# Inverse row sums of both attentions as two wide parts from VectorE, spread by single-pass products behind the transpositions

**Profiler page.** One profiled execution on the slowest core, in us unless ns is written; L12 is line 12 of the kernel. 1 busy time (PEld: TensorE's weight loads), 2 busy tenths in 40 slices (PEclk: granted clock), 3 DMA queues, 4 the chain that ended last, 5 costly groups with the idle time before them and its releaser, 6 DMA issues.

```text
span 2389.2 us, 36221 instructions
## 1 busy us (share of the span) xinstructions
PE 2333.6 (98%) x15466; PEld 1871.5 (78%) x15466; DVE 1178.0 (49%) x1356; ACT 783.1 (33%) x1209; POOL 1127.9 (47%) x771
## 2 busy tenths in 40 slices
PE   7999999999999899999999999999999999999999
PEld 6888888667779868878888887888778887766777
DVE  7811111564295365666767666333455216755621
ACT  4233331433322121244444442010433105665521
POOL 5477763323224278577777773433652231004221
PEclk9999999999999999999999999999999999999999
DMA  5233322101100046422222234222213112101023
GB/s 203 80 106 107 106 95 64 36 27 54 53 27 24 28 162 209 137 75 80 86 91 80 88 98 176 97 98 80 53 36 115 46 52 52 26 8 30 2 71 124
DMA packets 208250, 189.83 MB, mean 79 GB/s; under 512 B 16714, under 2 KB 186929, under 8 KB 207834
## 3 DMA queue, kind: packets, MB, share of 16 engines
q1 hardware_dynamic: 208090, 187.51, 25.0%
HBM read 141.31 MB, written 45.13 MB: 78 GB/s over the span
## 4 chain that ended last, share of the span: by engine, by line
PE 89%; DVE 6%; POOL 2%; ACT 1%; issue 1%; DMA 1%; SPq 0%; DVEq 0%; POOLq 0%; ACTq 0%
PE gp L1286 8%; PE gp L1288 8%; PE gp L1287 8%; PE sm L1847 3%; PE sm L1848 3%; PE sm L1849 3%; PE gp L1847 3%; PE gp L1848 3%; PE gp L1849 3%; PE gp L1976 3%; PE gp L1432 2%; PE gp L1434 2%; PE gp L1433 2%; PE gp L1992 2%; PE sm L1464 2%; PE gp L1464 2%
## 5 line engine op out<-in xcount | busy, mean ns | idle before, releaser
L990 POOL CAST w_hi<-w_raw 128x1024 fp32r<-128x1024 f32 (+1 forms) x97 | 107.3, 1106 | 682.7 <-PE gp L1288 317.5
L992 POOL TENSOR_TENSOR w_lo<-w_raw,w_hi 128x1024 fp32r<-128x1024 f32 (+1 forms) x105 | 284.4, 2709 | 8.3 <-ACT w_hi L2427 0.5
L1286 PE MATMUL gp<-h_hi,w_hi 128*128 128x512 f32 x656 | 260.5, 397 | 0.0
L1288 PE MATMUL gp<-h_hi,w_lo 128*128 128x512 f32 x656 | 255.4, 389 | 0.0
L1287 PE MATMUL gp<-h_lo,w_hi 128*128 128x512 f32 x656 | 255.3, 389 | 0.0
L1286 PEld LDWEIGHTS gp<-h_hi,w_hi 128*128 128x128 f32 x656 | 123.2, 188 | 29.8 <-issue 4.9
L1287 PEld LDWEIGHTS gp<-h_lo,w_hi 128*128 128x128 f32 x656 | 123.2, 188 | 27.4 <-issue 2.4
L1288 PEld LDWEIGHTS gp<-h_hi,w_lo 128*128 128x128 f32 x656 | 123.1, 188 | 25.8
L1200 POOL TENSOR_TENSOR w_lo<-w_sum,w_hi 128x512 fp32r<-128x512 f32 x66 | 95.7, 1451 | 43.5 <-ACT w_hi L2486 43.5
L2893 DVE TENSOR_TENSOR_SCAN sb_run<-sb_keep,ones_row 128x128 f32<-128x128 f32 (+7 forms) x32 | 74.1, 2355 | 84.8 <-POOL sb_keep L1038 84.8
L2653 ACT ACTIVATE att_s<-att_s,small 128x896 f32<-128x896 f32 (+7 forms) x128 | 97.6, 766 | 2.4 <-DVE small L3381 2.4
(11 more groups left out here) (661 smaller groups left out, 6376.2 us busy)
## 6 DMA issues: line engine op xcount, KB each, us to landing
w_raw<-in_w_in SPq DMA_DIRECT2D x67, 512.0 KB, 3.9
gate_in<-gates_spill SPq DMA_DIRECT2D x30, 512.0 KB, 4.3
gates_spill<-gate_out SPq DMA_DIRECT2D x28, 512.0 KB, 5.9
w_raw<-in_w_up SPq DMA_DIRECT2D x22, 512.0 KB, 5.1
up_raw<-in_w_up SPq DMA_DIRECT2D x22, 512.0 KB, 5.1
g_spill<-hid SPq DMA_DIRECT2D x22, 512.0 KB, 2.6
g_stage<-g_spill SPq DMA_DIRECT2D x22, 512.0 KB, 4.3
w_raw<-in_w_down SPq DMA_DIRECT2D x22, 512.0 KB, 3.6
```

Of the source, the lines that this page charges most:

```text
L990: pool.tensor_copy(w_hi[:, t % 2, 0:n], w_raw[:, t % 2, 0:n]).then_inc(s["w_high"], 1)
L992: pool.tensor_tensor(w_lo[:, t % 2, 0:n], w_raw[:, t % 2, 0:n], w_hi[:, t % 2, 0:n].bitcast(F32), ALU.subtract).then_inc(s["w_split"], 1)
L1286: pe.matmul(o, wh, hi[:, k0 + k, c], start=(k == 0), stop=False)
L1288: mm = pe.matmul(o, wl, hi[:, k0 + k, c], start=False, stop=(k == n - 1))
```

**Starting point.**

- time, median of 3: 2390.58 us
- profiled execution: 2390.94 us, span 2389.2 us
- TensorE matmul: 2333.6 us busy, 98%
- VectorE: 1178.0 us busy, 49%
- ScalarE / GpSimd: 783.1 us, 33% / 1127.9 us, 47%
- granted TensorE clock: 0.996
- chain that ended last: 89% TensorE, 6% VectorE
- the products that spread the inverse sums (L1986): 256 records, from 1994.9 to 2286.7 us
- `reciprocal` (L3387): 32, 171 to 178 ns each
- on the chain while units 7 and 3 are apart: VectorE's scores, 2056.86 to 2059.22 us, then the scores of unit 3 on TensorE from 2059.28 us

**Task.**

```python
# first attention, one pattern (the three are then weighted by their denominators)
p = jnp.exp(s - m)
den = jnp.sum(p, axis=-1)
o = jnp.einsum('bnrhqk,bnkrhd->bnqrhd', p, vw) / den_q[..., None]
# second attention, one block of 128 queries
p = jax.nn.softmax(s, axis=-1)
o = jnp.einsum('bhqk,bkhd->bqhd', p, v)
# then, for both
mixed = jnp.concatenate([o_a * jax.nn.silu(z_a), o_b * jax.nn.silu(z_b)], axis=-1)
```

**Modification.** VectorE, having taken the reciprocal of four row sums, writes them over 64 columns each as fp32r (`root_hi`), and then what that rounding left (`root_lo`). TensorE no longer multiplies a broadcast column (fp32, 64 columns of weights for each head) by the identity, four products a pair, but a 128-column tile of both heads by an fp32r identity: two products (high and low) for each unit, also four a pair. These products move from the head of `output`, behind the scores of pair g + 2, to directly behind `turn(g)`, together with their waits for `at_o_taken` and `at_root`.

```diff
+        ident_r = at("ident_r", [P, P], FR, A0 + 68 * K)
+        root_hi = at("root_hi", [P, 2, 4, C], FR, H0 + 44 * K)
+        root_lo = at("root_lo", [P, 2, 4, C], FR, H0 + 46 * K)
...
-                def output(g):
+                def shares(g):
                     if g >= 1:
                         pe.wait_ge(s["at_o_taken"], g)
                     pe.wait_ge(s["at_root"], g + 1)
-                    for u in at_pair(g):
-                        for hh in range(2):
-                            pe.matmul(at_o_place(1, u)[C * hh:C * hh + C, :], at_small(2, u, hh).to_broadcast([P, C]),
-                                      ident[:, :], start=True, stop=True, skip_group_check=True)
+                    for n, u in enumerate(at_pair(g)):
+                        for part in (root_hi, root_lo):
+                            both = part[:, g % 2, 2 * n:2 * n + 2, :].rearrange("p h c -> p (h c)")
+                            pe.matmul(at_o_place(1, u), both, ident_r[:, :], start=(part is root_hi),
+                                      stop=(part is root_lo), skip_group_check=True)
+
+                def output(g):
                     for r, i, pieces in at_chunks(g):
...
                     turn(g)
+                    shares(g)
                     if more:
                         z(a) if apart else z(a, b)
                     output(g)
...
+                    dve.tensor_copy(ident_r[:, :], ident[:, :])
...
                 def roots(g):
                     dve.wait_ge(s["at_p"], 4 * (g + 1))
-                    dve.reciprocal(at_small_pair(2, g), at_small_pair(1, g)).then_inc(s["at_root"], 1)
+                    wait.after(dve.reciprocal(at_small_pair(2, g), at_small_pair(1, g)))
+                    wide = at_small_pair(2, g).rearrange("p (n o) -> p n o", o=1).to_broadcast([P, 4, C])
+                    wait.after(dve.tensor_copy(root_hi[:, g % 2], wide))
+                    dve.tensor_tensor(root_lo[:, g % 2], wide, root_hi[:, g % 2].bitcast(F32), ALU.subtract) \
+                        .then_inc(s["at_root"], 1)
```

**Estimate beforehand.** TensorE was taken to set the pace in both attentions. About +1.5 us per four pairs, eight times, gives 12 us, less about 1 us at the loop ends: +11 us, 2401.5 us, range 2391 to 2412.

**Effect.** Run time went up by 1.1%.

The changed kernel takes 2417.82 us (median of 6 runs, 2410.76 to 2419.61) against 2390.69 us before: ratio 1.0106, 95% interval 1.0096 to 1.0116. It is slower by 27 us, above the range of the prediction, which ended at 2412 us. The profiled execution took 2418.97 us with a span of 2417.2 us.

What follows compares the result with a forecast made beforehand.

Steps and rivals of the forecast that it cites:

- (0, 6): After this pair: TensorE stalls 0.6 us, plus 0.35 for the new products, minus 0.59 for the old spreading: +0.4 us.
- (1, 5): After this pair: old spreading was hidden behind VectorE's scores of the apart unit, the new one is on the chain: +0.35 us.
- The sign: Whole kernel: chances 0.68 slower by over 0.3%, 0.22 within, 0.10 faster by over 0.3%.
- the pair ahead of the 24 transpositions: After (2, 4): chunk 4 waits for the odd copy until 4.96 us instead of 4.26, then 0.35 of products: +1.05 us.
- the price of the new products: Spreading on TensorE: four single-pass products cost 0.22 to 0.48 us, taken as 0.35, against 0.59 us a pair before.
- the stretch with the output of (7, 3): After (7, 3), output 2.62 us: 4.54 us of work on TensorE covers VectorE, so -0.24 us.
- That the new products run in several passes: Slower rival: short fp32r products need more than one pass, adding some 0.5 us a pair, about 2417 us; no separate chance.
- That VectorE's operations prove too cheap to stall anything: Faster rival: no stall, products 0.22 us, about 0.9 us gained per four pairs, 2383 us; faster by over 0.3%: 0.10.

**Why the prediction was wrong.**

**The main cause, outright.** The change put the spreading of the inverse sums directly behind the transpositions, and gave VectorE two operations between taking the scores and releasing the output. TensorE then waits for VectorE in every round (four pairs of query blocks: (0, 6), (1, 5), (2, 4), (7, 3)): a round of four pairs rose from 27.82 to 30.00 us in the first attention and from 33.14 to 35.36 us in the second, eight rounds, 17.5 of 27 us. Each half was measured in the first attention: the earlier place alone adds 1.41 us a round (2401.06 us), VectorE's work alone 0.74 us (2400.88 us), the single-pass products alone, with VectorE's work off the chain, 0.46 us. The three do not add up, since the waits overlap. With the products put back behind the scores and all else as changed the kernel took 2399.03 us; of what came back, 9 us are in the rounds, and most of the rest are the two long collisions with GpSimd below, which did not fall together there, and a granted clock of 1.00 at the start of the second attention.

**The sign and the mechanism were right.** I had forecast a loss because VectorE would be late: `gated` (VectorE multiplies the output of the pair before, and so frees its place in PSUM) was to end 4.27 us after the scores, and the odd copy behind it (VectorE's half of the copies of the transpositions, which TensorE waits for) at 4.96; the trace of after has 4.18 us (2077.94 to 2082.12) and 4.79 us. For the pair ahead of the 24 transpositions +1.05 us was forecast and +1.09 measured (7.16 to 8.25 us).

**The step that failed first: the price of the new products.** I priced the four single-pass products at 0.35 us against 0.59 and counted 0.24 us of gain a pair. There is no gain. The four stand 0.11 us apart, 0.44 us in all, and beginning the output apart from them costs another 0.15 us: 1.90 us instead of 1.75, 2.77 instead of 2.62. Where TensorE has waited, the four take 0.66 us. So the stretch with the output of (7, 3), where I had forecast a pure gain, came out at +0.02 us instead of -0.24, (0, 6) at +0.64 instead of +0.4, (1, 5) at +0.44 instead of +0.35: a round +2.18 us instead of +1.5, over eight rounds about 5 us of the 16 us by which the forecast was off. The fp32 products were no slower: with 64 columns of weights for each head their records follow each other at 0.055 us (48 in 2.62), so eight of them and one entry of 0.15 us make the 0.59 us. The Trainium skill, in "TensorE: Matmul & The Clock Gate", section "LDWEIGHTS (loading the stationary operand)", puts a weight load at columns over 1.2 ns whatever the rows, 107 ns for 128 columns. By that rule the trace agrees: in the changed kernel the weight loads of the new products start at 2045.30, 2045.41, 2045.52 and 2045.63 us, 0.11 us apart. By that rule again, one load of 128 columns takes as long as two of 64, so four single-pass products have nothing to save against four fp32 ones of two loads each.

**The step that was missing: VectorE's new instructions beside GpSimd's.** The sum had no term for it. When GpSimd split a block of weights in the first attention, the copy took 0.92 us instead of 0.29 and the subtraction 2.52 us instead of 0.43; TensorE was held 3.78 us and then ran part of the next 5.5 us at 1.2 GHz (mean granted clock 0.69). That stretch took 12.57 us where its like takes 8.25: 4.3 us. With GpSimd's subtraction replaced by a fill it took 8.82 us. At the start of the second attention a subtraction of 2.45 us lay beside GpSimd's product of 2.39 us; from the first head sums to the first long output that part took 92.5 us against 87.2 us, 5.3 us more, of which some 3 us are beyond the round's 2.2. That these 3 us are this collision was read from the trace; no run took it away alone. The Trainium skill, in "SBUF — State Buffer", section "SBUF: two separate sides", says that VectorE and GpSimd share a pair of ports as an exclusive lock, held for a whole instruction, and that an instruction of VectorE with two inputs in SBUF contends only with one of GpSimd that reads SBUF. The trace agrees in this: the subtraction was held by GpSimd's subtraction (2.52 us) and not by its fill (0.43 us), and the two operations of `gated`, which read one input from PSUM, stayed at 0.39 to 0.42 us throughout. It disagrees in one place, and the measurement decides: GpSimd's product with one factor for each row reads SBUF too, and held neither of VectorE's instructions. The timeline of the kernel with the products back behind the scores:

```profile
2167.88 2.85 POOL L1252 TENSOR_SCALAR q_tile<-q_tile,q_scaled 128x1024 f32<-128x1024 f32 x1
2169.15 0.29 DVE L3397 CAST root_hi<-small 128x256 fp32r<-128x256 f32 x1
2169.48 0.42 DVE L3398 TENSOR_TENSOR root_lo<-small,root_hi 128x256 fp32r<-128x256 f32 x1
```

**What is left.** Rounds 17.5, the two collisions 4.3 and some 3: 25 us. The profile of after is 28.0 us longer than that of before; 2.7 us of the rest lie ahead of the first attention, where the change adds only the copy of the identity on VectorE (0.22 us at 1921.5 us, which nobody waited for). The first transposition starts at 1993.4 instead of 1990.7 us, and anywhere between 1987.6 and 1992.6 us in the kernels of the experiments, which have that copy too. I call that scatter; it was not tested.

**The rivals.** That the new products run in several passes would have given 2417 us, the measured time, and is false: each leaves one record where an fp32 product leaves two, and the four take 0.44 us, not some 0.5 us more than the 0.35 forecast. The right number here is luck, from a wrong mechanism. That VectorE's operations prove too cheap to stall anything is refuted by the round of 28.56 us with them alone, against 27.82 us.

**What to carry to other kernels.**

Before an operation is moved ahead on the engine that sets the pace, follow the other engine's chain from the last common event to the semaphore it waits for: VectorE with its bare reciprocal was through 3.42 us after the scores, and TensorE in the new order needs it at 3.67 us, so 0.25 us were left for 0.75 us of new work. Price a short product by its weight load, not by its passes: here one pass with 128 columns of weights took 0.11 us, as long as an fp32 product of two records with 64 columns. And look at what GpSimd runs beside every new instruction of VectorE on SBUF: moving the two operations to idle time of VectorE made the kernel 10 us slower than leaving them on the chain (2409.57 against 2399.03 us).

**What the runs showed of the hardware that was not expected.**

- A copy of one tensor from SBUF to SBUF (128 x 256, fp32 to fp32r, broadcast source, 0.29 us) is held by GpSimd's casts (0.92 and 0.86 us), fills (1.06 us) and subtractions (2.49 us) beside it. A subtraction of two tensors in SBUF is held by a subtraction (2.52 us) and a cast (1.14 us) but not, in the one case seen, by a fill (0.43 us). Neither is held by GpSimd's product with one factor for each row, 2.85 us long: in three kernels both ran inside it in 0.29 and 0.42 to 0.43 us.
- That copy runs faster for each column than the others: VectorE's copy of 512 columns from PSUM takes 0.69 us and its subtraction of 256 columns 0.42 us, about 0.27 us for 256 columns, by which 256 columns of the copy would take 0.42 us and not 0.29 (an estimate from these three).
- After TensorE had waited 3.78 us the granted clock averaged 0.69 over the next 5.5 us, and eight transpositions took 1.70 us instead of 1.09. Where the wait was shorter, with GpSimd's subtraction replaced by a fill, the clock stayed at 1.00.
- The first of a group of products with 64 columns of weights comes 0.15 us late behind products with 128 (eight records at 0.055 us are 0.44 us, and take 0.59): before, spreading and output shared one such entry. With only the place of the fp32 products changed each pays its own: spreading 0.59 us, output 2.77 us.
